# Two SBUF tensors lengthened to whole lines of 64 bytes in a two-block transformer kernel

### What does this kernel compute?

```python
for i in range(DEPTH):                      # first block
    h = x + 0.5 * swiglu(rms_norm(x, norm_ffn1[i]), w_ffn1_in[i], w_ffn1_out[i])
    u = rms_norm(h, norm_mix[i])
    q, k, v, c, g = jnp.split(u @ w_in[i], splits, axis=-1)
    y_attn = window_attention(q, k, v, sink[i], rel_bias) @ w_attn_out[i]
    c = depthwise_conv(c_val * jax.nn.sigmoid(c_gate), conv_w[i], conv_b[i])
    y_conv = jax.nn.silu(layer_norm(c, conv_ln_g[i], conv_ln_b[i])) @ w_conv_out[i]
    h = h + (g_attn * y_attn + g_conv * y_conv) @ w_o[i]
    h = h + 0.5 * swiglu(rms_norm(h, norm_ffn2[i]), w_ffn2_in[i], w_ffn2_out[i])
    x = h + (p[i] @ w_pe_proj[i]) * jax.nn.sigmoid(rms_norm(h, norm_pe[i]) @ w_pe_gate[i])
for layer in range(DEPTH):                  # second block
    proj = rmsnorm(x, ln1_g[layer]) @ w_in[layer]
    mixed = jnp.concatenate([out_a, out_b, out_c], axis=-1)   # three attentions of proj
    x = x + mixed @ w_o[layer]
    u = rmsnorm(x, ln2_g[layer]) @ w_up[layer]
    x = x + jnp.square(jax.nn.relu(u)) @ w_down[layer]
return rmsnorm(x, final_g)
```

### What was edited?

The table of constants in `cst` takes 782 fp32 columns (3,128 bytes a partition); `at["all"]` is rounded up to 784 (3,136 bytes), in SBUF and in the DRAM input that it is loaded from. The table of the norms, `rs_all`, takes 13 rows of 8 values (416 bytes a partition); it gets a fourteenth row that nothing uses (448 bytes).

```diff
     ):
         at[name] = n
         n += w
-    at["all"] = n
+
+    at["all"] = -(-n // 16) * 16
     return at
...
         sm2 = sb("sm2", [128, 160])
-        rs_all = sb("rs_all", [128, 13, 8])
+        rs_all = sb("rs_all", [128, 14, 8])
         mh = sb("mh", [128, 16])
```

### What does the profiler show before the change?

How to read it: one execution, slowest core, us unless ns; L and a number is a source line. 1 busy time by engine, 2 the same in 40 slices (tenths; PEclk the granted TensorE clock), 3 DMA queues, 4 the chain that set the end, 5 groups by cost and what they waited for, 6 DMA issues and landing times.

```text
span 1867.2 us, 28854 instructions
## 1 busy us (share of the span) xinstructions
PE 1804.8 (97%) x11386; PEld 1617.3 (87%) x11386; DVE 1104.5 (59%) x1591; ACT 889.4 (48%) x1296; POOL 26.6 (1%) x31
## 2 busy tenths in 40 slices
PE   7789999999999999999999999999999999899998
PEld 7789897889988899888879998788798988889896
DVE  5265477765545655457776554567565556756553
ACT  5153455644434544445554444566454446645352
POOL 0000000000000000001000000000000000000000
PEclk9889999999999999999999999999999999999999
DMA  7574543355545454453344555444255543325551
GB/s 281 87 281 174 190 138 113 132 190 181 181 171 190 173 190 181 158 203 113 113 169 176 183 173 192 156 150 136 90 184 193 188 156 118 131 91 203 184 181 42
DMA packets 46059, 305.02 MB, mean 163 GB/s; under 512 B 4928, under 2 KB 6080, under 8 KB 12264
## 3 DMA queue, kind: packets, MB, share of 16 engines
q1 hardware_dynamic: 45928, 303.18, 46.6%
HBM read 300.02 MB, written 3.15 MB: 162 GB/s over the span
## 4 chain that ended last, share of the span: by engine, by line
PE 77%; issue 12%; DVE 5%; ACT 3%; DMA 3%; POOL 0%; DVEq 0%; POOLq 0%; ACTq 0%; SPq 0%
PE ps L465 12%; PE ps L466 12%; PE ps L467 12%; PE ps L493 11%; PE ps L494 11%; PE ps L495 11%; DMA raw<-in_w 2%; DVE wlo L1446 2%; PE ps L513 1%; PE ps L588 1%; PE ps L771 1%; ACT whi L954 1%; PE ps L795 1%; PE ps L598 1%; PE ps L620 1%
## 5 line engine op out<-in xcount | busy, mean ns | idle before, releaser
L1446 DVE TENSOR_TENSOR wlo<-raw,whi 128x2048 fp32r<-128x2048 f32 (+2 forms) x382 | 656.7, 1729 | 513.7 <-ACT whi L954 512.4
L954 ACT ACTIVATE whi<-raw 128x2048 fp32r<-128x2048 f32 (+2 forms) x382 | 552.7, 1461 | 381.9 <-PE ps L467 245.4
L493 PE MATMUL ps<-x_hi,wlo 128*128 128x256 f32 x2048 | 584.5, 285 | 23.3 <-DVE wlo L1446 23.3
L495 PE MATMUL ps<-x_hi,whi 128*128 128x256 f32 x2048 | 581.4, 284 | 0.2 <-issue 0.2
L494 PE MATMUL ps<-x_lo,whi 128*128 128x256 f32 x2048 | 581.4, 284 | 0.0
L493 PEld LDWEIGHTS ps<-x_hi,wlo 128*128 128x128 f32 x2048 | 395.0, 193 | 25.8 <-DVE wlo L1446 25.1
L494 PEld LDWEIGHTS ps<-x_lo,whi 128*128 128x128 f32 x2048 | 395.1, 193 | 0.5
L495 PEld LDWEIGHTS ps<-x_hi,whi 128*128 128x128 f32 x2048 | 394.9, 193 | 0.4 <-issue 0.4
L466 PE MATMUL ps<-wlo,hid_hi 128*128 128x512 f32 x608 | 241.9, 398 | 0.0
L465 PE MATMUL ps<-whi,hid_hi 128*128 128x512 f32 x608 | 239.7, 394 | 0.0
L467 PE MATMUL ps<-whi,hid_lo 128*128 128x512 f32 x608 | 239.3, 394 | 0.0
(11 more groups left out here) (245 smaller groups left out, 1470.3 us busy)
## 6 DMA issues: line engine op xcount, KB each, us to landing
raw<-in_w SPq DMA_DIRECT2D x263, 1024.0 KB, 4.8
raw<-in_w SPq DMA_DIRECT2D x12, 768.0 KB, 4.3
raw<-in_w SPq DMA_DIRECT2D x10, 512.0 KB, 3.3
raw<-in_w SPq DMA_DIRECT2D x4, 576.0 KB, 3.6
line_scratch<-line SPq DMA_DIRECT2D x1, 2048.0 KB
raw<-in_w SPq DMA_DIRECT2D x2, 864.0 KB, 4.5
bias<-line_scratch SPq DMA_DIRECT2D x1, 1536.0 KB, 12.5
h<-in_x SPq DMA_DIRECT2D x2, 512.0 KB, 5.9
```

What stands on the lines that cost most here:

```text
L493: e.matmul(o, wl, x_hi[:, c, :], start=first and n == 0 and m % 2 == 0, stop=False)
L495: i = e.matmul(o, wh, x_hi[:, c, :], start=False, stop=last and n == len(spec[2]) - 1 and m % 2 == 1)
L954: e.activation(w_at(whi, j, off, n), raw[:, j % RAW, off:off + n], ACT.Copy).then_inc(s_hi, count)
L1446: e.tensor_tensor(w_at(wlo, j, off, n), raw[:, j % RAW, off:off + n], f32(w_at(whi, j, off, n)), ALU.subtract).then_inc(s_lo, count)
```

### What were the times without the change?

| | |
|---|---|
| median of 3 runs | 1868.89 us (1868.76 to 1873.14) |
| the profiled execution's own time | 1869.03 us |
| its span in the trace | 1867.2 us |
| TensorE busy (matmul) | 1804.8 us, 97% |
| VectorE busy | 1104.5 us, 59% |
| ScalarE busy | 889.4 us, 48% |
| mean granted TensorE clock | 0.99 |
| DMA, mean over the span | 163 GB/s, 305.02 MB |
| chain that ended last | PE 77%, issue 12%, DVE 5%, ACT 3%, DMA 3% |

### Faster or slower?

Run time stayed within half a per cent, down by 0.33%.

The changed kernel takes 1864.87 us (median of 8 runs, 1862.82 to 1866.03) against 1870.59 us before (8 runs, 1868.30 to 1873.67): ratio 0.9967, 95% interval 0.9957 to 0.9978. It is 6 us faster, where next to no difference was forecast. The eight runs before stand in two groups, four of 1868.3 to 1868.9 us and four of 1872.3 to 1873.7; the trace before is of an execution of 1869.03 us.

What follows compares the result with a forecast made beforehand. TensorE was taken to bound the kernel almost everywhere, busy 1804.8 of 1867.2 us. From 1868.9 us, 0 for the moved operands plus 0.5 us for the write of line gave about 1869.3 us, range 1865.5 to 1873.5.

Steps and rivals of the forecast that it cites:

- the comparison of tiles that start on a line: In the kernel before, operands past a line against on it: matmul 394 against 392 ns, VectorE 684 against 685, ScalarE 592 against 596.
- the term for the matmuls: Matmuls whose operands the extra row of rs_all moves onto a line: 0 us; 2 ns each would give 3.6 us in all.
- the way to the fast side: Real line conflicts in the matmuls' weight loads, hidden by the compared pairs: about 4 us; faster by over 0.3% given 0.05.
- the constants' table moves nothing: Rounding cst moves the tensor behind it nowhere relative to a line of 64 bytes, as that tensor already began on one.
- the tensor `line` loses by the change: line starts 32 bytes past a line, so its write, ahead of a weight load, slows: 1.4 us, 0.5 us taken as likely.
- 33 lines of 64 bytes touched in place of 32: In the write of line, each copy of 2,048 bytes touches one more line: 3% of about 45 us, 1.4 us.

### Why was the prediction wrong?

**The forecast was next to no change, 1869.3 us in a range of 1865.5 to 1873.5; the measured time is 1864.87 us, ratio 0.9967 (0.9957 to 0.9978).** The main cause of the gain is the spacing of the 1,824 matmuls of 512 columns that load their weights from hid, in the second matrices of the feed-forward nets. They followed each other every 233.3 ns before and every 228.9 ns after, 8.05 us less over 1,811 intervals, in stages where TensorE is never idle. With the change in place and hid alone moved on by 32 bytes more, the interval was 233.3 ns and the time 1869.79 us, ratio to before 0.9995.

**The step that failed** was the comparison of tiles that start on a line, a multiple of 64 bytes, with tiles off one, from which the term for the matmuls was put at 0 us. It said that a matmul takes 394 ns with hid and 392 with x, that this is no difference with a direction, and that even the 2 ns would be worth at most 3.6 us. Those are durations of single matmuls that overlap, and of one of the three matmuls of a triple only. With hid_lo the duration was 394 ns before and 394 after, while the spacing in those stages fell by 4.4 ns; the other two fell from 398 to 391 and from 394 to 390 ns. The spacing was there to be read in the trace of the kernel before: 233.3 ns with hid against 227 with x, same shape, same clock. That is 6.3 ns for 1,824 matmuls, by estimate 11.5 us open to a change that moves hid. The forecast did name a hidden cost in the loads of weights as the way to the fast side, at about 4 us; it is 8.05 us, and a gain of over 0.3% had been given a chance of 0.05.

**That the constants' table moves nothing** was right: that half alone gave 0.9995 (0.9985 to 1.0004). The other half, the fourteenth row of `rs_all`, does it all.

**That the tensor `line` loses by the change** was right too. Its write to DRAM took 45.40 us where it had taken 44.55, and TensorE's wait behind it 19.8 us where it had been 19.2. That is 0.85 us, against 1.4 worked out and 0.5 put into the sum. The reason given, 33 lines of 64 bytes touched in place of 32, does not hold: with its source 32 bytes past a multiple of 64 the write took 45.4 us in two places, but 44.55 us, as before, in three kernels that had the source 128 bytes further on than the changed kernel.

**The change's own idea, whole lines of 64 bytes, is not the cause.** With everything behind x moved 128 bytes on, hid was on whole lines, its interval 233.3 ns, and the kernel took 1870.03 us, ratio to before 1.0003. With every tensor moved 32 bytes on, hid, x, whi and wlo all off a line, the interval was 228.9 ns and the time 1862.14 us, ratio 0.9966 (the write of `line` was 1.7 us shorter here than in the changed kernel). What fits all eight kernels is the distance, modulo 256 bytes, between the tile that is loaded as weights and the tile that is streamed:

| loaded, streamed | distance mod 256 | interval | seen in |
|---|---|---|---|
| hid, x or p, whi/wlo (512 columns) | 0 | 226.7 to 227.3 ns | x in all kernels that keep it; hid moved on by 64; p where hid moved on by 32 |
| hid, whi/wlo | 192 | 228.9 ns | the changed kernel; every tensor moved on by 32 |
| hid, whi/wlo | 160 | 233.3 ns | the kernel before; the constants alone |
| hid, whi/wlo | 224 | 233.3 ns | hid moved on by 32 |
| hid or p, whi/wlo | 64 | 233.3 to 233.5 ns | all behind x moved on by 128; x moved on by 32 (hid by 128 with it); p where hid moved on by 64 |
| x, whi/wlo | 32 | 233.3 ns | x moved on by 32 |
| whi/wlo, x (256 columns) | 0 | 120.0 ns | all kernels that keep x |
| whi/wlo, x | 224 | 116.7 ns | x moved on by 32 |

In the first block hid starts 17 times 256 bytes behind where it starts in the second, and both had 233.3 ns before and 228.9 after, which fits a pattern that repeats after 256 bytes; one that repeats after 128 does not fit, with 233.3 at 64 and 228.9 at 192. Distances of 96 and 128 were not tried. The change moved hid from a distance of 160 to one of 192. It was luck that 192 is a better one; 0 is better still. p (`p_hi`, `p_lo`, the operand of one more product of 512 columns) bears this out: it stands behind hid in the same opening, moved only as a side effect, and took the interval of the distance that it came to.

**What it does not explain.** Why the distance matters was not tried: the two reads could meet in the same part of SBUF, or something of the instruction's own could be slower. Reads and writes by others are not it: in 12 us near the end, in which VectorE, ScalarE, GpSimd and the DMAs all stood still, the spacing was 233.3 ns before and 228.8 after. The Trainium skill's page "SBUF — State Buffer", section "Who interferes with whom", gives TensorE two independent read ports, one for the streamed operand and one for the weights. By that rule alone, the distance between the two tiles would make no difference; the runs show 6.6 ns in 233.3, and the measurement decides. The Trainium skill's page "TensorE: Matmul & The Clock Gate", section "Back-to-back issue gap", has the spacing in a stream set by the load and the matmul together; the trace agrees in so far as moving the loaded tile alone took the spacing from 228.9 to 226.7 ns.

**From 8.05 to 6 us.** The two traces differ by 3.7 us in span. Followed from matmul to matmul, the changed kernel was 1.0 us ahead before the write of `line` was issued, and lost 0.9 us over that write. Mixer stretches at the lower granted clock gave back 5.8 us and took 1.7. With the 8.05 us of hid that makes 4.0 us; the remaining 0.3 us are spread over smaller differences. The medians differ by 5.7 us. Of the kernel before only an execution of 1869.03 us was traced, while half of its eight runs took 1872.3 to 1873.7 us; what those did otherwise stays open.

### What carries over to other kernels?

Judge a matmul in a stream by the spacing of starts, or by the count in a window without idle time, and not by the duration of one. When the same shape is spaced differently with two stationary tiles at the same clock, look at how far, modulo 256 bytes, each stands from the tile that is streamed with it; a few unused bytes are enough to try another distance. In this kernel a distance of 0 was the best of the six tried for 512 columns (226.7 ns against 228.9 at 192 and 233.3 at the others), but not the better of the two tried for 256 (120.0 ns, against 116.7 at 224), so it is to be measured for each shape.

### What did the runs show of the hardware that was not expected?

- The spacing of fp32r matmuls went by the distance of their two operands in SBUF, modulo 256 bytes: for 512 columns 226.7 ns at 0, 228.9 at 192, 233.3 at 32, 64, 160 and 224. Moving all tensors together by 32 bytes changed none of the intervals.
- With x moved on by 32 bytes, the 6,144 matmuls of 256 columns that stream it followed each other every 116.7 ns in place of 120.0.
- The write of `line`, 1,024 copies of 2 KB read from 8 partitions, took 43.72 us with the source at 128 past a multiple of 256, 44.55 at 64 and at 224, and 45.4 at 96 and at 160. Each value is from one to three traces, and whole lines of 64 bytes don't order them.
- VectorE and ScalarE showed nothing: hid_lo is written in 684 and 685 ns, qkcT in 592 and 592.
